# Two quarters of a unit ahead of the norm's statistics, and another order of the first loads

**Trace summary.** How to read it: one execution, slowest core, us unless ns; L and a number is a source line. 1 busy time by engine, 2 the same in 40 slices (tenths; PEclk the granted TensorE clock), 3 DMA queues, 4 the chain that set the end, 5 groups by cost and what they waited for, 6 DMA issues and landing times.

```text
span 1381.7 us, 25566 instructions
## 1 busy us (share of the span) xinstructions
PE 1357.1 (98%) x10657; PEld 1319.7 (96%) x10657; DVE 814.5 (59%) x1026; ACT 653.6 (47%) x832; POOL 125.1 (9%) x186
## 2 busy tenths in 40 slices
PE   8999999999999999999999999999999999999997
PEld 7999999898898999999999999999989899999997
DVE  4555545388876655554555555455888665555432
ACT  5333344356677533333343334343766864333333
POOL 0200001030002300000120000012100041000010
PEclk9999999999999999999999999999999999999999
DMA  6754445443313544435565444554323344444452
GB/s 198 227 160 144 126 133 147 129 150 93 94 63 125 160 151 152 152 114 147 167 187 183 145 148 124 148 156 125 122 65 100 114 132 143 145 144 140 127 145 79
DMA packets 228011, 190.12 MB, mean 138 GB/s; under 512 B 6093, under 2 KB 225654, under 8 KB 227926
## 3 DMA queue, kind: packets, MB, share of 16 engines
q1 hardware_dynamic: 224992, 181.02, 43.0%
q0 software_dynamic: 2416, 7.55, 1.9%
q10 hardware_dynamic: 518, 0.38, 0.1%
HBM read 184.92 MB, written 5.59 MB: 138 GB/s over the span
## 4 chain that ended last, share of the span: by engine, by line
PE 92%; DVE 3%; ACT 2%; DMA 1%; issue 1%; POOL 0%; SPq 0%; DVEq 0%; ACTq 0%; POOLq 0%
PE psum L716 23%; PE psum L718 22%; PE psum L717 22%; PE psum L873 5%; PE psum L875 4%; PE psum L874 4%; PE psum L818 2%; PE psum L823 1%; PE psum L898 1%; DMA raw<-in_w_ffn_gate 1%; PE psum L900 1%; PE psum L899 1%; ACT lm L1398 0%; DVE Vn L1841 0%; PE psum L1018 0%
## 5 line engine op out<-in xcount | busy, mean ns | idle before, releaser
L1170 ACT ACTIVATE whi<-raw 128x2048 fp32r<-128x2048 f32 (+1 forms) x154 | 260.7, 1693 | 533.7 <-PE psum L718 528.2
L716 PE MATMUL psum<-hh,whi 128*128 128x320 f32 x1408 | 437.9, 311 | 3.9 <-DVE wlo L1580 3.2
L1580 DVE TENSOR_TENSOR wlo<-raw,whi 128x2048 fp32r<-128x2048 f32 (+1 forms) x154 | 310.8, 2018 | 218.3 <-ACT whi L1170 218.2
L717 PE MATMUL psum<-hl,whi 128*128 128x320 f32 x1408 | 436.8, 310 | 0.0
L718 PE MATMUL psum<-hh,wlo 128*128 128x320 f32 x1408 | 436.7, 310 | 0.0
L716 PEld LDWEIGHTS psum<-hh,whi 128*128 128x128 f32 x1408 | 266.0, 189 | 5.6 <-DVE wlo L1580 3.4
L717 PEld LDWEIGHTS psum<-hl,whi 128*128 128x128 f32 x1408 | 266.0, 189 | 0.1
L718 PEld LDWEIGHTS psum<-hh,wlo 128*128 128x128 f32 x1408 | 265.9, 189 | 0.0
L716 PE MATMUL psum<-act_hi,whi 128*128 128x320 f32 x704 | 217.9, 309 | 0.0
L718 PE MATMUL psum<-act_hi,wlo 128*128 128x320 f32 x704 | 217.4, 309 | 0.0
L717 PE MATMUL psum<-act_lo,whi 128*128 128x320 f32 x704 | 217.4, 309 | 0.0
(11 more groups left out here) (350 smaller groups left out, 1420.2 us busy)
## 6 DMA issues: line engine op xcount, KB each, us to landing
raw<-in_w_ffn_gate SPq DMA_DIRECT2D x44, 1024.0 KB, 5.3
raw<-in_w_ffn_up SPq DMA_DIRECT2D x44, 1024.0 KB, 5.4
raw<-in_w_ffn_down SPq DMA_DIRECT2D x64, 704.0 KB, 4.6
raw<-in_w_in SPq DMA_DIRECT2D x30, 1024.0 KB, 5.5
raw<-in_w_out SPq DMA_DIRECT2D x8, 1024.0 KB, 5.0
bias_copies<-bias_row POOLq DMA_DIRECT2D x2, 768.0 KB, 7.0
tok<-in_x_prompt SPq DMA_DIRECT2D x2, 512.0 KB
bias<-bias_copies POOLq DMA_DIRECT2D x2, 512.0 KB, 5.2
```

Of the source, the lines that this page charges most:

```text
L716: pe.matmul(out, wh, hi[:, k0 + k, :], start=start and k == 0, stop=False)
L717: pe.matmul(out, wh, lo[:, slot[k] if slot else k0 + k, :], start=False, stop=False)
L1170: ins = A(whi[:, slot_of(u), 0:n], raw[:, u % RAW, 0:n], ACT.Copy)
L1580: V.tensor_tensor(wlo[:, s, 0:n], raw[:, u % RAW, 0:n], whi[:, s, 0:n].bitcast(F32), ALU.subtract).then_inc(lo_done, 1)
```

**Old kernel.**

| | before |
|---|---|
| median of 3 runs | 1378.45 us (1376.77 to 1386.68) |
| the profiled execution's own time | 1383.56 us |
| span of the profile | 1381.7 us |
| PE busy | 1357.1 us (98%) |
| DVE busy | 814.5 us (59%) |
| ACT busy | 653.6 us (47%) |
| POOL busy | 125.1 us (9%) |
| DMA | 190.12 MB, mean 138 GB/s |

**Computes.**

```python
def rmsnorm(x, g):
    y = x * lax.rsqrt(jnp.mean(x * x, axis=-1, keepdims=True) + EPS)
    return y * g

def swiglu(x, w_gate, w_up, w_down):
    return (jax.nn.silu(x @ w_gate) * (x @ w_up)) @ w_down

for l in range(DEPTH):                      # DEPTH = 2, D_MODEL = 1024, D_FF = 2816
    x = x + 0.5 * swiglu(rmsnorm(x, norm_ffn1[l]), w_ffn1_gate[l], w_ffn1_up[l], w_ffn1_down[l])
    m, st = token_mix(rmsnorm(x, norm_mix[l]), w_in[l], ...)   # h @ w_in, 3 head groups, @ w_out
    x = x + m
    x = x + 0.5 * swiglu(rmsnorm(x, norm_ffn2[l]), w_ffn2_gate[l], w_ffn2_up[l], w_ffn2_down[l])
y = rmsnorm(x, norm_final)
```

**Change tried.** In the list of TensorE's steps `stat` moves from the first place to behind the first two quarters of the first unit and the turn of the cached keys (`bkc`). The first weight unit comes in two transfers of 512 KB with a semaphore each, and ScalarE waits for the first ahead of block 0, for the second ahead of block 4. Six transfers of vectors move from ScalarE's queue at the start to SyncE's queue behind the third weight unit.

```diff
--- before.py
+++ after.py
@@ -92,7 +92,7 @@
 
 
 PE_WORK = work("""
-stat part:0:0 bkc part:0:1 part:0:2 part:0:3 part:1:0 part:1:1 part:1:2 part:1:3 tail sA:0 part:3:0 part:3:1 ba
+part:0:0 bkc part:0:1 stat part:0:2 part:0:3 part:1:0 part:1:1 part:1:2 part:1:3 tail sA:0 part:3:0 part:3:1 ba
 part:3:2 sB:0 part:3:3 sA:1 part:4:0 part:4:1 sB:1 part:4:2 part:4:3 part:5:0 dcol part:5:1 part:5:2 D:1 part:5:3 D:0
 part:6:0 part:6:1 part:6:2 part:6:3 btok:0 part:7:0 pT:0 part:7:1 D:2 pT:1 part:7:2 G:2 part:7:3 part:8:0 G:1 btok:1
 G:0 part:8:1 part:8:2 part:8:3 part:9:0 part:9:1 btok:2 part:9:2 oB:0 part:9:3 Y:2:2 Y:0:2 Z:0:2 Y:1:2 sB:2 Z:2:2 sB:3
@@ -382,6 +382,7 @@
         lo_done = sem("lo_done")
         unit_used = sem("unit_used")
         par_loaded = sem("par_loaded")
+        first_there = sem("first_there")
         par_turned = sem("par_turned")
         first_hi = sem("first_hi")
         first_lo = sem("first_lo")
@@ -518,9 +519,33 @@
             def view(w, layer, row0, rows, col, cols):
                 return w[layer, row0:row0 + rows, col:col + cols].rearrange("(k p) c -> p k c", p=P)
 
+            def first_unit(src):
+                sp.wait_ge(lo_done, 1)
+                for c, there in ((0, first_there), (1, landed[0])):
+                    k = slice(c * KD // 2, (c + 1) * KD // 2)
+                    dst = raw[:, 0, c * SLOT // 2:(c + 1) * SLOT // 2].rearrange("p (k c) -> p k c", k=KD // 2)
+                    sp.dma_start(dst, src[:, k, :]).then_inc(there, 16)
+
+            def vectors():
+                for w, at, n in ((norm_mix, R_MIX, 8), (norm_ffn2, R_F2, 8), (gdn_norm, R_GDN, 1)):
+                    sp.dma_start(parrow[at:at + n, :, :], w.rearrange("a (b p) -> b a p", p=P)).then_inc(par_loaded, 16)
+                sp.dma_start(parrow[R_CONV:R_CONV + 4 * CB, :, :], conv_w.rearrange("a j (b p) -> (j b) a p", p=P)
+                             ).then_inc(par_loaded, 16)
+                sp.dma_start(parrow[R_STATE:R_STATE + PAD * CB, :, :],
+                             state_conv.rearrange("a e j (b p) -> (e j b) a p", p=P)).then_inc(par_loaded, 16)
+                sp.dma_start(parrow[R_FINAL:R_FINAL + 8, :, :],
+                             norm_final.rearrange("(b p) -> b p", p=P)[:, None, :].to_broadcast([8, DEPTH, P])
+                             ).then_inc(par_loaded, 16)
+
             def ffn_units(layer, u0, wg, wu, wd):
                 for j in range(NJ):
+                    if u0 == U_FFN1 and layer == 0 and j == 0:
+                        first_unit(view(wg, 0, 0, D_MODEL, 0, 256))
+                        load(0, 1, view(wu, 0, 0, D_MODEL, 0, 256))
+                        continue
                     load(layer, u0 + 2 * j, view(wg, layer, 0, D_MODEL, j * 256, 256))
+                    if u0 == U_FFN1 and layer == 0 and j == 1:
+                        vectors()
                     load(layer, u0 + 2 * j + 1, view(wu, layer, 0, D_MODEL, j * 256, 256))
                 for b in range(KD):
                     for r in range(2):
@@ -1262,16 +1287,7 @@
                 next_input(KD - 1)
 
             act.dma_start(cst[:, 0:FIRST_CONSTS], consts[:, 0:FIRST_CONSTS]).then_inc(ident_loaded, 16)
-            for w, at, n, loaded in ((norm_ffn1, R_F1, 8, x_loaded), (norm_mix, R_MIX, 8, par_loaded),
-                                     (norm_ffn2, R_F2, 8, par_loaded), (gdn_norm, R_GDN, 1, par_loaded)):
-                act.dma_start(parrow[at:at + n, :, :], w.rearrange("a (b p) -> b a p", p=P)).then_inc(loaded, 16)
-            act.dma_start(parrow[R_CONV:R_CONV + 4 * CB, :, :], conv_w.rearrange("a j (b p) -> (j b) a p", p=P)
-                          ).then_inc(par_loaded, 16)
-            act.dma_start(parrow[R_STATE:R_STATE + PAD * CB, :, :],
-                          state_conv.rearrange("a e j (b p) -> (e j b) a p", p=P)).then_inc(par_loaded, 16)
-            act.dma_start(parrow[R_FINAL:R_FINAL + 8, :, :],
-                          norm_final.rearrange("(b p) -> b p", p=P)[:, None, :].to_broadcast([8, DEPTH, P])
-                          ).then_inc(par_loaded, 16)
+            act.dma_start(parrow[R_F1:R_F1 + 8, :, :], norm_ffn1.rearrange("a (b p) -> b a p", p=P)).then_inc(x_loaded, 16)
             act.preload_act_table_set(LN_EXP)
             me = Engine(act, "act_step")
             act.wait_ge(ident_loaded, 16)
@@ -1296,8 +1312,8 @@
             for k in range(KD):
                 act.wait_ge(x_turned, k + 1)
                 me.do(A(hh[:, k, :], psum[:, k, 0:T], ACT.Copy, scale=column(0, G_ROW["f1"] + k)), "hh_f1")
-                if k == 0:
-                    act.wait_ge(landed[0], 16)
+                if k in (0, KD // 2):
+                    act.wait_ge(landed[0] if k else first_there, 16)
                 done, count = (first_hi, k + 1) if k < KD - 1 else (hi_done, 1)
                 A(whi[:, 0, k * 256:k * 256 + 256], raw[:, 0, k * 256:k * 256 + 256], ACT.Copy).then_inc(done, 1)
                 act.wait_ge(done, count)
```

**Effect.** The kernel now needs 0.73% less time.

| | before | after |
|---|---|---|
| median | 1379.82 us (10 runs, 1376.77 to 1387.37) | 1371.11 us (10 runs, 1369.47 to 1371.91) |
| ratio, 95% interval | | 0.9927 [0.9911, 0.9944] |
| span of the profile | 1381.7 us | 1370.1 us |
| PE busy | 1357.1 us (98%) | 1351.1 us (99%) |

The ratio stands for a gain of about 10.1 us (7.7 to 12.3); the two medians differ by 8.7 us.

The account below looks back on a forecast made before the run. TensorE, busy 98% of the span, was taken as the bound. Norm 2 x (2.8 + 1.7) = 9.0 us plus opening 1.2 us made 10.2 us: 1368.3 us, range 1364.5 to 1373.0.

Parts of the forecast that it names:

- The wait: Start of the mixing norm: TensorE's wait for GpSimd's last sum goes, 2.8 us in each of two layers, 5.6 us.
- 24 products put ahead of the step: Mixing norm: two quarters, 24 matmuls at 0.146 us, about 3.5 us, outlast the wait, so the sum is ready.
- The clock: Behind the mixing norm's wait: matmuls of 0.47 us, later 0.31, speed up; about 1.7 us more per layer goes.
- The opening: Kernel start: half the first weight unit lands 1.5 us sooner, first product about 13.3 us instead of 14.40; counted 1.2 us.
- the way to a slower kernel: Opening: vectors land after 28 us, hold token statistics while the later reciprocal root delays splits; about 1383 us; slower 0.03.
- The rival forecast: Mixing norm: the clock loss stays, only 6 to 7 us won; called likelier than the slower case, no own chance given.

**Why the prediction was right.**

**The main cause.** The statistics step behind two quarters takes TensorE's wait for GpSimd's sum out of the mixing norm of both layers, and with it the half-clock products behind that wait. With this move alone the kernel took 1371.95 us, where before takes 1380.45 (5.4 to 12.6 us gained) and the whole change 1371.11. In its trace the stretch from the last down product to the second unit of `w_in` takes 7.9 us a layer instead of 12.5.

**The wait: 5.6 us forecast.** TensorE's list of waits had 5.6 us for the sum, 2.8 a layer; after the change the entry is gone. The forecast that 24 products put ahead of the step, 3.5 us, cover the 2.8 us held with 0.9 us to spare: the sum was ready at 256.59 us and asked for at 257.51. With one quarter ahead of the step instead of two, 0.8 us a layer of the wait stayed and the kernel took 1375.41 us.

**The clock: 3.4 us forecast.** This is the term that had to be argued: the rows of before show slow products behind the wait (0.47 us each, 0.31 later), but not that the wait makes them slow. The forecast was 1.7 us a layer. With the wait kept but filled with 18 products whose result is not used, the unit's products ran at 0.31 us, and the stretch was 1.6 us a layer shorter (10.95 us instead of 12.54). With the loads alone changed and the wait left idle, the products were slow behind it in layer 1 and not in layer 0 of one execution, and the stretches were 12.52 and 10.98 us. Half-rate products stood behind 7 of the 8 full waits that were traced (two layers each of the kernel before and of the three kernels in which only loads were changed), and behind none of the 8 norms where the wait was covered, filled or cut to 0.8 us. The Trainium skill's page "TensorE: Matmul & The Clock Gate", Part 1: The HAM clock gate, says of a kernel's start that the same kernel counts 6, 11 or 14 slow matmuls from run to run. Behind the waits here the number varied too: none in one norm of eight, about a dozen in the others.

What of these 3.2 us the whole run keeps is less sure. The kernel with the wait filled gained 1.3 us by the medians, not 3.4 (interval from 3.7 gained to 0.6 lost). The mean granted clock of the timed executions is 0.9923 before (52 runs), 0.9947 after (10), 0.9948 with the step moved alone (6), 0.9934 with the wait filled (12). A share s missing from the clock costs at most s times the span: 10.6 us before, 7.3 after, 7.1 and 9.1. By this estimate the change itself won back up to 3.3 us of clock, near the 3.4 forecast, and the filled wait only 1.5. The two sets of runs of before (29 and 23) differ by 1.4 us in the same estimate, so these are rough figures. In the traces the clock was low in the band part of the mixing stage, where small products wait for VectorE, in 2 of 8 stages with the full wait and in 5 of 8 without it. Whether a clock loss taken away at the norm tends to come back there, or these few executions only fell that way, stays open; more traces of one kernel would tell.

**The opening: 1.2 us forecast.** The change of the loads alone gained 1.6 us by the medians, from 3.5 gained to 0.7 lost, so the size is borne out only roughly. The step was that half of the first unit lands about 1.5 us sooner and that VectorE's copies and splits then set the first product's start, at 13.3 us. The half transfers did take away nearly all of ScalarE's 1.71 us for the weights (0.40 us left with the halves alone, none with the vectors moved too). But VectorE did not set the start: the first product came at 12.67 us, right behind the turning of x on TensorE, which began 1.1 us sooner (7.98 us instead of 9.07), where 0.4 at most was allowed for. Part of this is the one traced execution of before: three other traces with the old opening begin the turning at 8.47 to 9.00 us and the first product at 13.72 to 14.02, so there the start is 1.1 to 1.4 us later than after. Another 1.0 us was won between the first product and the third unit, which the forecast left out. That 1.2 is near the 1.6 of the medians is therefore partly luck. The moved vectors, feared as the way to a slower kernel, are there on time: in the trace they have landed by 17.8 us, TensorE turns them at 25.7, and its longest wait in the opening is the same 3.2 us as before.

**The sum.** 9.0 + 1.2 = 10.2 us forecast. The ratio gives 10.1 us (7.7 to 12.3), the medians 8.7, and 1371.11 us lies within the range of 1364.5 to 1373.0. The rival forecast, that the clock loss stays and only 6 to 7 us are won, lies outside that interval. The predicted 1368.3 us counted from 1378.45, three runs of before; ten runs gave 1379.82. So 1.4 of the 2.8 us between 1368.3 and 1371.11 are the base, and the rest is gain that did not come by the medians. Counted in the traces' stretches the change is worth more than was forecast, 9.2 us in the two norms and 2.1 to 2.4 at the third unit; why the whole run shows 1 to 3 us less than that stays open.

**What to carry to other kernels.**

On an engine that is busy 98% of the span, look for the few waits it still has and ask what independent work is already in reach there: here a product can begin before the norm's factor is known, because the factor is only needed when the product is read out. Price such a wait with what comes behind it too, if the next rows run slower than the same rows elsewhere: here 2.8 us of waiting cost 4.3 to 4.6 us of the stretch around it. Then check on the whole run whether that price is won back: filling the wait, which should have given 3.2 us, gave 1.3. And put at least as much work ahead as the wait is long: one quarter, 1.8 us of products, left 0.8 us, two left none.

**What the runs showed of the hardware.**

In 7 of 8 cases TensorE went from 2.4 to 1.2 GHz behind a wait of 2.8 us, in none of 2 behind one of 0.8 us. The slow products came after the wait, when it was already at work again: granted clock 1.00 in 256 to 260 us, where it worked 1.20 of 4 us, and 0.50 in 260 to 263 us, where it worked all of the time.

Small loads slowed large ones that ran beside them. The loads of the first 45 us, in 40 steps of 1.125 us, before:

```profile
GB/s 0 69 187 369 415 226 180 265 302 348 349 349 348 349 343 87 0 0 0 26 153 369 376 324 371 244 15 0 0 7 0 0 44 296 383 429 419 272 8 52
```

and after:

```profile
GB/s 0 80 212 397 419 231 278 346 348 350 349 349 350 346 133 0 0 36 175 380 370 348 350 214 7 0 0 0 0 0 136 371 398 432 412 105 16 107 277 315
```

In the seventh to ninth step (6.8 to 10.1 us), with the vector loads in flight, 180, 265 and 302 GB/s became 278, 346 and 348. The trace of before is the lowest of its kind. Over all traces the seventh step does not tell the two orders apart: 180 to 259 GB/s in the five with the vectors ahead, 204 to 278 in the three with them moved. The eighth and ninth do: 265 to 320 and 302 to 340 against 346 to 348 and 347 to 348. The Trainium skill's page "DMA: Bandwidth & Descriptors", section "Issuing engines are not separate DMA queues", says that transfers of all issuing engines run on the same 16 DMA engines and interleave; the rows agree, since the vectors were issued on ScalarE's queue and x and the weights on SyncE's.
